# An expert's 129 to 160 tokens in one job, the extra ones on column quarters, and the job loop written out

## The chip, the core and the metric

The kernel runs on one core of a Trainium2 chip. The metric is the device time of one execution in microseconds, as a median of several runs. Every number below comes from those times, from the profile page of one execution, or from a view of its trace. TensorE is called PE, VectorE DVE, ScalarE ACT, GpSimd POOL, and SyncE SP.

## What is computed

A trunk of two layers over 256 tokens of width 1024, all in float32. Each layer has attention in a window beside a Fourier mixing, and then a channel mixer. The first layer's mixer is one dense SwiGLU; the second's is a mixture of eight experts, of which each token takes the two with the highest logits:

```python
logits = (t @ w_router).astype(jnp.float32)
top_vals, top_idx = lax.top_k(logits, TOP_K)            # TOP_K = 2 of 8
top_w = jax.nn.softmax(top_vals, axis=-1)
gates = jnp.sum(jax.nn.one_hot(top_idx, N_EXPERTS, dtype=jnp.float32) * top_w[..., None], axis=1)
for e in range(N_EXPERTS):
    out = out + gates[:, e:e + 1].astype(t.dtype) * swiglu(t, e_gate[e], e_up[e], e_down[e])
# swiglu(h, w_gate, w_up, w_down) = (silu(h @ w_gate) * (h @ w_up)) @ w_down
```

The weights of one expert are 1024 x 3584 for gate and up, 3584 x 1024 for down: 44 MB in 42 granules of 1 MB. 256 tokens with two experts each are 512 assignments, on average 64 an expert.

## The kernel before

Everything is written by hand, engine by engine, with semaphores. Two mixers (`mix`), a dense SwiGLU and the router come first; the change touches only what follows them, the expert layer.

**Jobs.** The router counts how many tokens chose each expert and gives each chosen token a slot. A job is up to 128 slots of one expert. Jobs 0 to 7 are the first 128 tokens of experts 0 to 7; an expert with over 128 gets one more job behind them (`big`, `over`, `before_`), with the same weights read again. The table `jobtab` holds the expert of each job, whether it has more than 64 tokens, and the number of jobs. Every engine loops over the jobs with a `Fori` whose bound it reads from the table, reads with `read_wide` which kind this job is, and takes one of two bodies.

**Gather and scatter.** A job's tokens are picked by a matmul with a 0/1 matrix: `gather` multiplies `hs` (tokens in their order) with `selG`, and the result goes to banks 0 and 1. At the end `scatter` multiplies `selS`, which holds the gates, with the job's result `ysb`, and DVE adds it to `xs` (`add_x`). DVE makes `selG` for the next job (`next_way_in`) and `selS` for this one (`way_back`) during the job. The gather of job n + 1 stands ahead of the last down step of job n, and the scatter of job n - 1 behind strip 0 of job n.

**A large job** (more than 64 tokens, `large`) runs at the accuracy of float32 by three fast matmuls (`mm3`): each granule of weights is split by ACT into `whi` (`split_hi`) and by DVE into `wlo` (`split_lo`), and PE multiplies hi by hi, hi by lo and lo by hi, each 128 x 128 by 128 x 512. That is 12 matmuls for a granule and 504 for a job. The splits have a ring of three. The work goes in four strips of the hidden width (two halves of 512 each, the last strip one): `gu(s)` is gate and up, `act_T(s)` transposes the activations, `down(s)` the down projection. The order is gu(0), scatter of the job before, gu(1), act_T(0) inside it, and then down(s-1), act_T(s), gu(s+1) in turn (`in_order`).

**A small job** (`small`) multiplies in plain float32 straight from the landed granules. Its 64 columns use half of the array, so gate and up, or two k, go to the two column halves: outputs at partitions 0 to 63 and 64 to 127. It has 168 matmuls of 512 columns, each recorded as two.

**Loads.** SP issues the 42 granules of a job in order into 12 places (`PLACE`, `job_loads`); each waits by `w_used` until the place's last reader is done. The first 12 granules of the next job so come while this one is computed.

## Time and profile before

| | |
|---|---|
| median of three runs | 1479.82 us (1472.72, 1479.82, 1479.97) |
| profiled execution: time, span | 1472.96 us, 1471.1 us |
| PE busy | 1360.9 us, 93% |
| PE weight loads | 877.8 us, 60% |
| DVE busy | 645.1 us, 44% |
| ACT busy | 531.5 us, 36% |
| HBM read | 464.81 MB, 317 GB/s over the span |
| mean granted clock of TensorE | 0.978 |

The span is the time from the first to the last instruction; the run's time has 1.9 us more around it. The page's shares are means over the whole program, which has stages of different kinds: two mixers and the dense layer up to about 473 us, then the jobs. The views that matter are therefore those cut by time: busy time of each engine in a window, the timeline of one engine, and the waits of PE inside one job. In an `out<-in` pair the names are those of the buffers: a small job's x and activations lie in `zs`, a large job's in `hT_hi` and `actT`, selections and y in `probs`. The places for granules are `raw`, `side`, `cst`, `posT`, `probsT` and `hT_raw`.

### The profile page before, as it was taken

To read this page: it belongs to the slowest core of one execution; us is meant where nothing else is said; L and a number is where in the kernel's file an instruction comes from. 1 tells how busy PE (TensorE), PEld (TensorE's weight loads), DVE (VectorE), ACT (ScalarE), POOL (GpSimd) and SP (SyncE) were. 2 spreads that over 40 slices of the span, in tenths; PEclk is the share of its full clock that TensorE was granted. 3 is DMA by queue.
4 is the path that set the end of the run, shared out by engine and by line. 5 is a ranking of instruction groups with operands and counts; after the bars stand their busy time and mean duration, and the time that the engine had idled before them with its cause. 6 is when DMAs were issued, how large, how long until landed. Compare 5 with 4: busy or idle time off the path is not lost.

```text
span 1471.1 us, 16933 instructions
## 1 busy us (share of the span) xinstructions
PE 1360.9 (93%) x6252; PEld 877.8 (60%) x6253; DVE 645.1 (44%) x651; ACT 531.5 (36%) x584; POOL 11.5 (1%) x24
## 2 busy tenths in 40 slices
PE   7999999998987998888999999997988999997977
PEld 5777888887775333326788788533324888533323
DVE  5655445446554200106987888300202898300200
ACT  4644443434442000005677677100002677100000
POOL 0010000000000000000000000000000000000000
PEclk9999999999996999999999999999998999999999
DMA  9276555554035999999999779999999989999996
GB/s 338 99 113 219 196 175 196 190 180 157 1 116 230 363 408 412 413 411 410 375 385 411 304 294 410 388 411 409 413 409 412 412 319 410 390 412 408 413 410 267
DMA packets 125289, 466.60 MB, mean 317 GB/s; under 512 B 7447, under 2 KB 9623, under 8 KB 107192
## 3 DMA queue, kind: packets, MB, share of 16 engines
q1 hardware_dynamic: 124112, 462.63, 80.6%
q0 software_dynamic: 1120, 3.25, 1.6%
q8 instruction: 38, 0.62, 0.2%
q14 instruction: 11, 0.09, 0.0%
q10 hardware_dynamic: 8, 0.00, 0.0%
HBM read 464.81 MB, written 1.05 MB: 317 GB/s over the span
## 4 chain that ended last, share of the span: by engine, by line
PE 72%; DMA 19%; DVE 3%; issue 2%; ACT 2%; SPq 2%; ACTq 0%; DVEq 0%
PE bank L504 69%; DMA raw<-in_e_down_dram 6%; DMA raw<-in_e_gate_dram 5%; DMA probsT<-in_e_up_dram 3%; DMA posT<-in_e_gate_dram 3%; DMA side<-in_e_gate_dram 2%; SPq L341 2%; DVE wlo L1273 1%; ACT whi L979 1%; PE bank L853 1%; PE bank L808 1%; PE bank L527 1%; PE bank L698 0%; ACT hT_hi L1017 0%; DVE hT_lo L1273 0%
## 5 line engine op out<-in xcount | busy, mean ns | idle before, releaser
L504 PE MATMUL bank<-whi,hT_hi 128*128 128x512 f32 (+1 forms) x1056 | 367.1, 396 | 18.7 <-DVE hT_lo L1273 6.9
L1273 DVE TENSOR_TENSOR wlo<-raw,whi 128x2048 fp32r<-128x2048 f32 (+1 forms) x124 | 281.4, 2274 | 122.6 <-ACT whi L979 122.1
L504 PE MATMUL bank<-raw,zs 128*64 128x512 f32 x1008 | 285.9, 604 | 15.6 <-DMA raw<-in_e_gate_dram 7.8
L979 ACT ACTIVATE whi<-raw 128x2048 fp32r<-128x2048 f32 x122 | 233.3, 1917 | 134.3 <-PE bank L504 134.3
L504 PE MATMUL bank<-wlo,hT_hi 128*128 128x512 f32 (+1 forms) x720 | 280.2, 389 | 0.0
L1273 DVE TENSOR_TENSOR probs<-bank,zs 64x512 f32<-64x512 f32 x42 | 27.7, 683 | 512.4 <-PE bank L504 392.2
L504 PEld LDWEIGHTS bank<-whi,hT_hi 128*128 128x128 f32 x1056 | 204.0, 193 | 65.6 <-issue 14.5
L504 PE MATMUL bank<-whi,actT 128*128 128x512 f32 x560 | 176.9, 392 | 0.9 <-DVE actT L1273 0.9
L504 PEld LDWEIGHTS bank<-raw,zs 128*64 128x64 f32 x1008 | 86.8, 138 | 137.7 <-issue 108.2
L504 PE MATMUL bank<-side,zs 128*64 128x512 f32 (+1 forms) x416 | 154.1, 593 | 12.3 <-DMA raw<-in_e_gate_dram 5.7
L504 PEld LDWEIGHTS bank<-wlo,hT_hi 128*128 128x128 f32 x720 | 138.6, 192 | 27.0 <-issue 0.7
L504 PE MATMUL bank<-whi,hT_lo 128*128 128x512 f32 (+1 forms) x384 | 147.0, 383 | 0.0
L1184 ACT ACTIVATE zs<-bank 64x512 f32<-64x512 f32 x42 | 25.0, 594 | 319.4 <-PE bank L504 319.4
L504 PEld LDWEIGHTS bank<-whi,actT 128*128 128x128 f32 x560 | 105.2, 188 | 23.9 <-issue 1.1
L1021 ACT ACTIVATE zs<-bank 128x256 f32<-128x256 f32 (+1 forms) x75 | 30.6, 425 | 231.6 <-PE bank L808 187.3
L504 PE MATMUL bank<-wlo,actT 128*128 128x512 f32 x280 | 109.9, 392 | 0.0
L504 PE MATMUL bank<-posT,zs 128*64 128x512 f32 x144 | 77.9, 692 | 14.0 <-DMA side<-in_e_gate_dram 14.0
L504 PE MATMUL bank<-cst,zs 128*64 128x512 f32 (+1 forms) x176 | 79.1, 594 | 8.6 <-DMA raw<-in_e_gate_dram 4.4
L504 PEld LDWEIGHTS bank<-side,zs 128*64 128x64 f32 (+1 forms) x416 | 50.2, 154 | 61.3 <-issue 59.4
L504 PEld LDWEIGHTS bank<-whi,hT_lo 128*128 128x128 f32 x384 | 72.7, 189 | 14.2
L504 PE MATMUL bank<-probsT,zs 128*64 128x512 f32 x144 | 60.8, 642 | 15.1 <-issue 7.9
L504 PE MATMUL bank<-hT_raw,zs 128*64 128x512 f32 x192 | 66.4, 597 | 2.3 <-DMA raw<-in_e_gate_dram 1.5
(167 smaller groups left out, 1108.7 us busy)
## 6 DMA issues: line engine op xcount, KB each, us to landing
raw<-in_e_down_dram SPq DMA_DIRECT2D x90, 1024.0 KB, 13.7
raw<-in_e_gate_dram SPq DMA_DIRECT2D x63, 1024.0 KB, 13.9
side<-in_e_gate_dram SPq DMA_DIRECT2D x36, 1024.0 KB, 14.0
raw<-in_e_up_dram SPq DMA_DIRECT2D x36, 1024.0 KB, 18.1
cst<-in_e_up_dram SPq DMA_DIRECT2D x27, 1024.0 KB, 12.9
side<-in_e_up_dram SPq DMA_DIRECT2D x27, 1024.0 KB, 16.8
probsT<-in_e_up_dram SPq DMA_DIRECT2D x18, 1024.0 KB, 17.4
posT<-in_e_gate_dram SPq DMA_DIRECT2D x18, 1024.0 KB, 18.1
```

The lines of the kernel that those rows point to most:

```text
L341: sp.dma_start(dst, src).then_inc(done, 16)
L504: return nc.tensor.matmul(o, a, b, start=start, stop=stop)
L527: m = nc.tensor.transpose(bank[i][:, k * P:(k + 1) * P], hs[:, t, at_:at_ + P], ident)
L808: m = nc.tensor.transpose(bank[2 + h][:, b * P:(b + 1) * P], down_rows(actg[:, h, :], b), ident)
L853: m = nc.tensor.transpose(bank[6 + h][:, b * P:(b + 1) * P], down_rows(actg[:, h, :], b), ident)
L979: nc.scalar.activation(whi[:, off % SPL, :], src, ACT.Copy).then_inc(hi_ready, count)
L1021: return nc.scalar.activation(o, i, ACT.Copy).then_inc(s, 1)
L1184: nc.scalar.activation(sgate[0:HALFP, h, :], bank[h][HALFP:P, :], ACT.Silu).then_inc(mo.silu, 1)
L1273: return nc.vector.tensor_tensor(o, a, b, op)
```

## The change

A third body, `tailed`, takes experts of 129 to 160 tokens in one job. `jobtab` now holds a kind: 0 up to 64 tokens, 1 up to 128, 2 from 129 to 160. An expert gets a second job only with more than 160 (`FULL`). Slots are numbered by 256 for an expert (`SLOTS`), so that the extra 32 have slots of their own: `selGT` picks them, `selST` brings them back.

The tailed body does what the large one does for 128 tokens, and beside it the extra tokens (up to 32) in plain float32 straight from the landed granules. A stationary tile of 32 tokens fills a quarter of the array's columns, so four matmuls go to the four quarters: gate and up of two halves (`gu_tail`), or two k of two output halves (`down_tail`), with outputs in bank 6 and bank 7 at partitions 0, 32, 64, 96. `gu_tail` of a pair of granules stands ahead of their last use by the main part, `down_tail(d)` ahead of `down_main(d)`. The order of the steps differs from `in_order`: the tail's gather, the scatter of the job before, gu(0), act_T(0), then for each s gu(s), down(s-1), act_T(s). The transposes go to banks 0 and 1 and 6. At the end the tail's y, in four parts, is added by four matmuls of 64 rows each.

The job loop is written out for the first eight jobs on PE, ACT, DVE and SP; a loop under an `If` follows for more. On each engine a job is now `If large`, `Else` with `If tailed`, `Else small`, in that order in the code. Of the large body's and the small body's own matmuls nothing changes. Both selections of a job do their part for the tail in every job (`select_tokens`), the way back only in a tailed one (`ways_back`).

The diff, cut: left out are definitions of semaphores and buffers, the lines of the router that number the slots, and the dispatch on ACT and DVE, which is that of PE.

```diff
--- before.py
+++ after.py
@@ -43,6 +43,9 @@
 SCALE = HEAD ** -0.5
 NJ = 12
 HALFP = P // 2
+QUAR = P // 4
+FULL, SLOTS = P + QUAR, 2 * P
+TAIL_PE, TAIL_ACT, TAIL_DVE = 10, 10, 4
...
         xT = hThi[:].rearrange("p k s -> p (k s)").rearrange("p (k s v) -> p k s v", k=KD, v=2)
+        sgT, actgT = zflat[:, 0:512], zflat[:, 512:1024]
+        xtail = zflat[:, 1024:1280].rearrange("p (k s) -> p k s", k=KD)
...
@@ -429,11 +444,14 @@
             first, rest = range(NSLOT), range(NSLOT, JOBG)
             job_loads(0, weights(0), first)
             njobs = read_jobs(sp)
-            with sp.Fori(0, njobs - 1) as n:
-                job_loads(n, weights(expert_of(n)), rest)
-                job_loads(n + 1, weights(expert_of(n + 1)), first)
-            job_loads(njobs - 1, weights(expert_of(njobs - 1)), rest)
-
+            job_loads(0, weights(0), rest)
+            for n in range(1, NE):
+                job_loads(n, weights(expert_of(n)), range(JOBG))
+            with sp.If(njobs > NE):
+                with sp.Fori(NE, njobs) as n:
+                    w = weights(expert_of(n))
+                    job_loads(n, w, first)
+                    job_loads(n, w, rest)
             for t in range(TT):
@@ -868,6 +886,126 @@
 
                 in_order(gu, down, act_T, act_ready, *around)
 
+            def tailed(n, scatter_last, gather_next, y_free):
+
+                base = n * JOBG + moe_base
+
+                def gu_main(s, q, v):
+
+                    i = GU[s][q] + v
+                    pe.wait_ge(lo_ready, base + i + 1)
+                    ks = 2 if s < 3 else 4
+                    for h in range(HALVES[s]):
+                        for kk in range(ks):
+                            k = ks * q + kk
+                            m = mm3(bank[2 * (1 - v) + h][:], xT[:, k, :, 0], xT[:, k, :, 1],
+                                    *block_of(i % SPL, kk * HALVES[s] + h), k == 0, k == KD - 1)
+                        if v and k == KD - 1 and h < HALVES[s] - 1:
+                            m.then_inc(fh_s, 1)
+                    return m
+
+                def gu_tail(s, q):
+
+                    w = [wait_landed(n, GU[s][q] + v) for v in range(2)]
+                    ks = 2 if s < 3 else 4
+                    for kk in range(ks):
+                        k = ks * q + kk
+                        for v in range(2):
+                            for h in range(HALVES[s]):
+                                at_ = kk * 512 * HALVES[s] + h * 512
+                                row = (2 * v + h) * QUAR
+                                m = mm(bank[6][row:row + QUAR, :], xtail[:, k, :], w[v][:, at_:at_ + 512],
+                                       k == 0, k == KD - 1)
+                    return m
+
+                def gu(s):
+
+                    if s == 0:
+                        pe.wait_ge(xlo_s, n * 2 + 2)
+                        pe.wait_ge(ta_s, n * TAIL_ACT + 1)
+                    gu_main(s, 0, 0)
+                    if s == 0:
+                        y_free()
+                    else:
+                        pe.wait_ge(ta_s, n * TAIL_ACT + 2 * s + 1)
+                    gu_tail(s, 0).then_inc(w_used, 1)
+                    if s:
+                        pe.wait_ge(mo.lo, n * CHUNKS + 2 * s)
+                    gu_main(s, 0, 1).then_inc(w_used, 1)
+                    for q in range(1, len(GU[s])):
+                        m = gu_tail(s, q)
+                        if q == len(GU[s]) - 1:
+                            m.then_inc(tp_s, 1)
+                        for v in range(2):
+                            gu_main(s, q, v).then_inc(w_used, 1)
+
+                def act_T(s):
+
+                    for h in range(HALVES[s]):
+                        pe.wait_ge(mo.act, n * CHUNKS + 2 * s + h + 1)
+                        for b in range(4):
+                            m = nc.tensor.transpose(bank[h if s < 3 else 1][:, b * P:(b + 1) * P],
+                                                    down_rows(actg[:, h, :], b), ident)
+                        m.then_inc(mo.T, 1)
+                    pe.wait_ge(td_s, n * TAIL_DVE + s + 1)
+                    for b in range(4):
+                        m = nc.tensor.transpose(bank[6][:, b * P:(b + 1) * P], down_rows(actgT, b), ident)
+                    m.then_inc(tp_s, 1)
+
+                def down_tail(s, d):
+
+                    i = DN[s][d]
+                    w = wait_landed(n, i)
+                    pe.wait_ge(ta_s, n * TAIL_ACT + 2 * s + 3)
+                    col = (d // 2) * QUAR
+                    for c in range(2):
+                        for kk in range(2):
+                            row = (2 * c + kk) * QUAR
+                            m = mm(bank[7][row:row + QUAR, :], actFT[:, 2 * (d % 2) + kk, col:col + QUAR],
+                                   w[:, (2 * kk + c) * 512:(2 * kk + c + 1) * 512], i == DN[0][0], i == JOBG - 1)
+                    return m
+
+                def down_main(s, d):
+
+                    i, h = DN[s][d], d // 2
+                    pe.wait_ge(lo_ready, base + i + 1)
+                    pe.wait_ge(mo.lo, n * CHUNKS + 2 * s + h + 1)
+                    for kk in range(2):
+                        b = 2 * (d % 2) + kk
+                        for c in range(2):
+                            m = mm3(bank[4 + c][:], actThi[:, h, b, :], actTlo[:, h, b, :], *block_of(i % SPL, 2 * kk + c),
+                                    i == DN[0][0] and kk == 0, i == JOBG - 1 and kk == 1)
+                    m.then_inc(w_used, 1)
+
+                for k in range(KD):
+                    for t in range(TT):
+                        m = mm(bank[2][:, k * QUAR:(k + 1) * QUAR], hs[:, t, k * P:(k + 1) * P], selGT[:, t, :],
+                               t == 0, t == TT - 1)
+                m.then_inc(tp_s, 1)
+                scatter_last()
+                gu(0)
+                act_T(0)
+                for s in range(1, STRIPS):
+                    gu(s)
+                    for d in range(4):
+                        down_tail(s - 1, d)
+                        down_main(s - 1, d)
+                    act_T(s)
+                gather_next(0)
+                pe.wait_ge(mo.lo, n * CHUNKS + CHUNKS)
+                gather_next(1)
+                for d in range(2):
+                    m = down_tail(STRIPS - 1, d)
+                m.then_inc(tp_s, 1)
+                for d in range(2):
+                    down_main(STRIPS - 1, d)
+                pe.wait_ge(ta_s, n * TAIL_ACT + TAIL_ACT)
+                for t in range(TT):
...
@@ -935,10 +1073,20 @@
             mix(1)
             router()
             njobs = read_jobs(pe)
-            with pe.Fori(0, njobs) as n:
-                wide = read_wide(pe, n)
+
+            def job(n):
+
+                kind = read_kind(pe, n)
+
+                def tail_added():
+                    pe.wait_ge(tadd_s, n * 4 + 1)
+
+                def no_tail():
+                    pe.sem_inc(tp_s, TAIL_PE)
+                    pe.sem_inc(tsc_s, 4)
 
                 def scatter_last():
+                    tail_added()
                     pe.wait_ge(yc_s, n * 2 + 2)
                     pe.wait_ge(gst_s, n + 1)
                     scatter(selS, ysb, 4, sca_s)
@@ -951,12 +1099,24 @@
                 def y_free():
                     pe.wait_ge(xadd_s, n * 4 + 4)
 
-                with pe.If(wide == 1):
+                with pe.If(kind == 1):
+                    tail_added()
                     pe.wait_ge(xlo_s, n * 2 + 2)
                     large(n, scatter_last, gather_next, y_free)
+                    no_tail()
                 with pe.Else():
-                    pe.wait_ge(xlo_s, n * 2 + 2)
-                    small(n, scatter_last, gather_next, y_free)
+                    with pe.If(kind == 2):
+                        tail_added()
+                        tailed(n, scatter_last, gather_next, y_free)
+                    with pe.Else():
+                        pe.wait_ge(xlo_s, n * 2 + 2)
+                        small(n, scatter_last, gather_next, y_free)
+                        no_tail()
+            for n in range(NE):
+                job(n)
+            with pe.If(njobs > NE):
+                with pe.Fori(NE, njobs) as n:
+                    job(n)
             pe.wait_ge(yc_s, njobs * 2 + 2)
             pe.wait_ge(gst_s, njobs + 1)
...
+                def silu(s):
+
+                    rows_ = HALVES[s] * QUAR
+                    act.wait_ge(tp_s, n * TAIL_PE + 2 * s + 2)
+                    nc.scalar.activation(sgT[0:rows_, :], bank[6][HALFP:HALFP + rows_, :], ACT.Silu).then_inc(ta_s, 1)
+                    for h in range(HALVES[s]):
+                        strip_done(n, s, h)
+                        nc.scalar.activation(actg[:, h, :], bank[h][:], ACT.Silu).then_inc(mo.silu, 1)
+
+                def actT(s):
+
+                    for h in range(HALVES[s]):
+                        act.wait_ge(mo.T, n * CHUNKS + 2 * s + h + 1)
+                        nc.scalar.activation(actThi[:, h].rearrange("p b s -> p (b s)"), bank[h if s < 3 else 1][:],
+                                             ACT.Copy).then_inc(mo.hi, 1)
+                    act.wait_ge(tp_s, n * TAIL_PE + 2 * s + 3)
...
+                copy(xtail.rearrange("p k s -> p (k s)"), bank[2][:, 0:KD * QUAR], ta_s)
+                start()
+                hi(1)
+                for s in range(STRIPS):
+                    at_ = GU[s][-1] + 2
+                    done = at_ + (3 if s == 0 else 6)
+                    if s == 0:
+                        hi(*range(2, at_ + 2))
+                    silu(s)
+                    hi(*range(at_ + 2, min(done, JOBG)))
+                    actT(s)
+                    if s + 1 < STRIPS:
+                        hi(*range(done, GU[s + 1][-1] + 4))
+                act.wait_ge(tp_s, n * TAIL_PE + TAIL_PE)
+                copy(ytail, bank[7][:], ta_s)
+
             for i in range(2):
                 act.wait_ge(row_s, i + 1)
                 copy(rows[:, 2 * i:2 * i + 2, :].rearrange("p a b -> p (a b)"), bank[2 + i][:], rowc_s)
             njobs = read_jobs(act)
...
-                nc.vector.tensor_scalar(big, count, float(P), None, ALU.is_gt)
-                nc.vector.tensor_scalar(late, place, float(P), None, ALU.is_ge)
+                nc.vector.tensor_scalar(big, count, float(FULL), None, ALU.is_gt)
...
+            def select_tokens(step):
+
+                for t in range(TT):
+                    nc.vector.tensor_scalar(tmpS[:, t * P:(t + 1) * P], iota, gslot[:, 0, t:t + 1], None, ALU.is_equal)
+                    m = nc.vector.tensor_scalar(tmpGT[:, t * QUAR:(t + 1) * QUAR], iota[:, 0:QUAR], gslotT[:, 0, t:t + 1],
+                                                None, ALU.is_equal)
                 step(m)
                 for t in range(TT):
-                    m = nc.vector.scalar_tensor_tensor(out=to[:, t, :], in0=io, scalar=gslot[:, 1, t:t + 1],
-                                                       in1=tmp[:, t * P:(t + 1) * P], op0=ALU.is_equal, op1=ALU.add)
-                m.then_inc(done, 1)
-
...
+                def product(s):
+
+                    rows_ = HALVES[s] * QUAR
+                    dve.wait_ge(ta_s, n * TAIL_ACT + 2 * s + 2)
+                    tt(actgT[0:rows_, :], bank[6][0:rows_, :], sgT[0:rows_, :], ALU.mult).then_inc(td_s, 1)
+                    for h in range(HALVES[s]):
+                        dve.wait_ge(mo.silu, n * CHUNKS + 2 * s + h + 1)
+                        tt(actg[:, h, :], bank[2 + h][:], actg[:, h, :], ALU.mult).then_inc(mo.act, 1)
+
...
+                lo(0)
+                for half in range(2):
+                    x_lo(n, half)
+                lo(1)
+                for t in range(TT):
+                    scattered(t)
+                for s in range(STRIPS):
+                    at_ = GU[s][-1] + 2
+                    done = at_ + (3 if s == 0 else 6)
+                    if s == 0:
+                        lo(*range(2, at_ + 2))
+                    product(s)
+                    lo(*range(at_ + 2, min(done, JOBG)))
+                    actT(s)
+                    if s + 1 < STRIPS:
+                        lo(done)
+                        if s == 0:
+                            ways_back()
+                        lo(done + 1)
+                        if s == 0:
+                            next_way_in()
+                        lo(*range(done + 2, GU[s + 1][-1] + 4))
+                for t in range(TT):
+                    for c in range(2):
+                        dve.wait_ge(tsc_s, n * 4 + 2 * t + c + 1)
+                        add_x((2, 3, 6, 7)[2 * t + c], t, c, tadd_s)
+
             mix(0)
```

## Rows read from the trace of the kernel before

**Rows 1.** Windows, one for each job: busy us of each engine (instructions), clock, DMA share

```profile
core 0: us, PE busy (x) PEld busy (x) DVE busy (x) ACT busy (x) POOL busy (x), PEclk, DMA share, GB/s
473.23:566.46 93.23, 88.98 (x405) 34.06 (x405) 9.80 (x20) 8.66 (x19) 0.00 (x0) 0.96 0.93 370
566.46:676.49 110.03, 90.70 (x404) 33.65 (x405) 13.42 (x24) 13.17 (x22) 0.00 (x0) 0.97 1.02 411
676.49:804.21 127.72, 127.55 (x573) 104.91 (x573) 110.40 (x72) 88.58 (x59) 0.00 (x0) 1.00 0.99 393
804.21:931.89 127.68, 127.52 (x573) 104.55 (x571) 105.90 (x68) 85.27 (x58) 0.00 (x0) 1.00 0.89 346
931.89:1026.99 95.10, 85.40 (x405) 32.25 (x405) 9.80 (x20) 9.79 (x20) 0.00 (x0) 1.00 1.01 401
1026.99:1133.65 106.66, 91.83 (x404) 34.21 (x405) 13.42 (x24) 12.41 (x20) 0.00 (x0) 0.95 1.02 411
...
1359.32:1471.10 111.78, 93.30 (x412) 35.22 (x412) 12.57 (x24) 7.93 (x16) 0.00 (x0) 0.97 0.91 364
```

**Rows 2.** Groups by line: a small job's silu, a large job's copy of gathered x

```profile
L1184 ACT ACTIVATE zs<-bank 64x512 f32<-64x512 f32 x42 | 25.0, 594 | 319.4 <-PE bank L504 319.4
L1159 ACT ACTIVATE hT_hi<-bank 128x512 fp32r<-128x512 f32 x6 | 3.4, 626 | 0.0
```

**Rows 3.** Timeline: start us, us, engine, operation; ends of job 7 and job 8

```profile
1355.42 1.09 ACT L1021 ACTIVATE probs<-bank 128x512 f32<-128x512 f32 x2 [3.21 <-PE bank L504]
1359.32 1.08 PE L504 MATMUL bank<-probsT,zs 128*64 128x512 f32 x1 [3.94 <-issue]
...
1462.44 1.09 ACT L1021 ACTIVATE probs<-bank 128x512 f32<-128x512 f32 x2 [6.78 <-PE bank L504]
1463.65 3.69 PE L504 MATMUL bank<-probs 128*128 128x512 f32 x8 [1.26 <-ACT probs L1021]
```

**Rows 4.** Waits of PE in job 3 (804 to 931 us)

```profile
PE bank L504 <- DVE wlo L1273: 0.2, 1, 0.2
```

**Rows 5.** Timeline of PE in job 1: pairs on column halves, and changes of mode

```profile
566.91 0.59 PE L504 MATMUL bank<-probsT,zs 128*64 128x512 f32 x1
566.94 0.59 PE L504 MATMUL bank<-posT,zs 128*64 128x512 f32 x1
567.34 0.59 PE L504 MATMUL bank<-probsT,zs 128*64 128x512 f32 x1
...
581.83 3.65 PE L504 MATMUL bank<-raw,zs 128*64 128x512 f32 x16 [1.48 <-DMA raw<-in_e_gate_dram]
585.41 3.70 PE L504 MATMUL bank<-probs 128*128 128x512 f32 x8
589.04 3.65 PE L504 MATMUL bank<-raw,zs 128*64 128x512 f32 x16
592.63 1.22 PE L808 MATMUL bank<-cst,probs 128*128 128x128 f32 x8
```

**Rows 6.** Timeline between job 2 and 3 (gather, y copy), and 3 and 4

```profile
795.13 3.74 PE L504 MATMUL bank<-probs,hs 128*128 128x128 f32 x32
804.41 1.09 ACT L1021 ACTIVATE probs<-bank 128x512 f32<-128x512 f32 x2 [0.83 <-PE bank L504]
931.57 0.40 PE L504 MATMUL bank<-whi,actT 128*128 128x512 f32 x1
931.89 0.64 PE L504 MATMUL bank<-probsT,zs 128*64 128x512 f32 x1
```

**Rows 7.** Timeline of job 3 at the end of strip 0; last, its chain

```profile
823.99 1.92 ACT L979 ACTIVATE whi<-raw 128x2048 fp32r<-128x2048 f32 x1 [0.88 <-PE bank L504]
825.94 2.29 DVE L1273 TENSOR_TENSOR wlo<-raw,whi 128x2048 fp32r<-128x2048 f32 x1 [0.51 <-ACT whi L979]
826.59 3.59 PE L504 MATMUL bank<-probs 128*128 128x512 f32 x8
828.15 1.28 DVE L1273 TENSOR_TENSOR probs<-bank,probs 128x512 f32<-128x512 f32 x2
835.78 0.94 PE bank L853 x8
```

**Rows 8.** Timeline of DVE ahead of the first gather: the selection

```profile
461.25 0.48 DVE L1574 TENSOR_SCALAR probs<-probs,small 128x128 f32<-128x128 f32 x2
461.77 0.61 DVE L1577 SCALAR_TENSOR_TENSOR probs<-probs,small 128x128 f32<-128x128 f32 x2
```

**Rows 9.** First matmul of jobs 1 and 5; last, the chain at job 2's start

```profile
566.46 0.61 PE L504 MATMUL bank<-probsT,zs 128*64 128x512 f32 x1 [0.37 <-DMA posT<-in_e_gate_dram]
1026.99 1.08 PE L504 MATMUL bank<-probsT,zs 128*64 128x512 f32 x1 [3.98 <-issue]
673.97 1.11 issue
```

138 lines of the change are left out of this document (105 added, 33 removed).

## Prediction, made blind

> **What bounds the kernel now.** I read the window view first, one window for each job of the expert layer, because the change touches nothing else of weight [rows 1]. The nine windows run from the first matmul of a job to the first of the next. Which is which follows from the shapes of their instructions: 573 matmul records are a large job, about 405 a small one, so the order is small, small, large, large, small, small, large, small, small. Two things bound them. A large job keeps PE busy for 127.52 of 127.68 us and leaves DMA at a share of 0.89. A small job has PE busy for 85 to 93 us, but lasts up to 111.78 us with DMA at 1.01 to 1.02 and about 411 GB/s: there the weights are the limit. A small job behind a large one takes 95.10 us, since 12 of its 42 granules have landed ahead; behind a small one it takes 106 to 112.
>
> Eight experts and nine jobs: one expert has two. The counts of group sizes say the same, 42 silus of a small job (7 each, so 6 jobs) and 6 copies of a gathered x (2 each, so 3 large ones) [rows 2]. Which expert it is, the routing of the reference tells, worked out with its inputs: 30, 38, 118, 143, 20, 30, 89, 44 tokens. Expert 3 has 143, so job 3 takes 128 and job 8, the last, takes 15, reading all 42 MB of the same weights again. 143 lies between 129 and 160, so after the change job 3 is of kind 2 and job 8 is gone: small, small, large, tailed, small, small, large, small.
>
> **What goes.** Job 8, the last one. I measure it between two equal points. When job 7 has ended, ACT copies its y at 1355.42; when job 8 has, at 1462.44 [rows 3]. The difference is 107.02 us. What follows the second copy (scatter, four additions, the store) follows the first one then, 8.7 us to the span's end. Job 7 loses nothing by having no follower: its granules are ahead of job 8's in the queue. Half-clock matmuls at 1359.32 and a gap of 3.94 us ahead of them are in the 107 and go too [rows 3].
>
> **What job 3 gains, on PE.** A large job has no idle PE: in job 3 it waited 0.2 us in all [rows 4]. So every us that the tail adds to PE is on the path, until the sum would reach what DMA needs, and that is less already. Six terms.
>
> (1) *Tail matmuls.* Gate and up: strips 0 to 2 have 4 quarters of 8 matmuls (2 k, gate and up, 2 halves), that is 12 blocks of 8, each matmul on its own 32 columns of the array; strip 3 has 2 blocks of 8, but with one half only, so two column quarters. Down: 14 granules of 4 matmuls. In all 168. Two at a time on column halves is what a small job does: records of the two start 0.03 us apart and repeat each 0.43 us [rows 5], and an fp32 matmul has two records (16 for 8 matmuls in the rows), so a pair costs 0.86 us. If four on quarters overlap like two on halves, four cost 0.86 us too. But PE's instructions then follow one another twice as fast: 16 (a weight load and a matmul per record) in 0.86 us is 53 ns each. The fastest run of instructions among these rows is the gather: 32 records with their loads in 3.74 us, the last record 0.28 us long, so one each 0.112 us and an instruction each 56 ns [rows 6]. I take the slower, 8 x 0.112 = 0.90 us for four. Gate and up: 12 x 2 x 0.90 = 21.6, and strip 3 2 x 4 x 0.86 = 6.9; down 14 x 0.90 = 12.6. Sum 41.1. The bounds: 0.855 for four gives 20.5 + 6.9 + 12.0 = 39.4; 1.71 for four (quarters no better than pairs) gives 41.0 + 6.9 + 23.9 = 71.8.
>
> The Trainium skill weighs in here: "TensorE: Matmul & The Clock Gate", Part 3, measured 3.07 times for four tiles in rows and 2.38 for three in columns, not the full factor. The small job's pairs have the full factor of two [rows 5], so here trace and page differ. By 3.07 four matmuls would cost an estimated 3.42 / 3.07 = 1.11 us and the 38 groups of four 8 us more; the sum goes without it.
>
> (2) *Switches between full and split array.* 14 blocks for gate and up and 13 for down (the last two lie together), each entered and left: 54. Their price from job 1: 8 pairs are 3.42 us by the pitch of 0.427 us, but from 581.83 to 585.41 it is 3.58, the scatter behind it (4 matmuls, 3.42) takes 3.63, the next block 3.59 [rows 5]. So 0.16 to 0.21 us, 0.185 as mean: 54 x 0.185 = 10.0 us. From below 0.09 us (931.57 to 931.89, less the 0.23 of an fp32r matmul [rows 6]), 4.9 us; from above 0.21, 11.3.
>
> "TensorEngine Tiling (Array Packing)", Key Properties, in the Trainium skill says that changing the tiling mode drains the engine. The rows agree and put a price on it; it speaks against so many small blocks, not against the change as a whole.
>
> (3) *Start of the job.* New and ahead of everything is the gather of the 32 extra tokens, 16 matmuls of 2 records on the same stationary tiles as the gather of 128, which took 3.74 us [rows 6]; I take 3.7 (from below 16 x 2 x 32 columns alone, under 1 us; the loads are the same though). Then `scatter_last` stands ahead of gu(0) instead of behind it, and it waits for the copies of the last y. On ACT these are now behind the copy of the tail's x, which waits for that gather: 0.38 + 1.09 us and the hops [rows 3, 6], about 2.0 us in which PE has nothing. Queued behind them on ACT is granule 1's split, on DVE the additions: y_free comes some 0.7 us after gu_main(0,0) has ended. Sum 6.4 us; from below 3, from above 10.
>
> (4) *act_T(0) right behind gu(0).* In a large job gu(1)'s first pair of granules lies between. Job 3 shows the latency: gu(0) ends at 826.59, the products start at 828.15, behind the split of 825.94, and take 0.64 each [rows 7]. A tail product of 0.68 us goes first now, so the last is done 3.5 us behind gu(0), and of that the transposes of the first half hide 0.5: 3.1 us idle. In later strips down(s-1), 11 us of matmuls, lies between, and nothing shows.
>
> (5) *Tail transposes*, 16 of 0.12 us (8 take 0.94 [rows 7]): 1.9 us. (6) *Tail scatter*, 4 matmuls of half the rows: 1.7 us if the halves overlap as column halves do, 3.4 if not; with a switch and the copy of ytail, which two down granules (5.5 us) hide, 2.2 us.
>
> Sum: 41.1 + 10.0 + 6.4 + 3.1 + 1.9 + 2.2 = 64.7 us, so job 3 goes from 127.7 to 192.4 us.
>
> **What is hidden.** ACT and DVE get 8 more operations of 0.6 to 0.7 us a strip at most, and their splits (1.92 and 2.29 us for a granule [rows 7]) are spread over 4.6 us of PE for each instead of 2.74; in job 3 they are busy 85 and 106 us of 127.7 [rows 1], so cover grows. If it were gone, each would cost its own length. DMA stands still some 90 us of job 3; job 4 finds its 12 granules as before. SP's queue has the same 42 loads a job, with no wait added; POOL has no work here. The second selection (`ways_back`, `select_tokens`) doubles some 2 us of DVE in the large and small jobs; in job 3 of before, where it had 0.2 us of PE idle behind it, I allow 1 us in each of two large jobs. Ahead of the first gather it lengthens the one stretch where all wait for DVE: four more operations of 0.3 us and a link, about 1 us [rows 8]. Together +3.
>
> **The loop written out.** Behind a small job the next body lies next in the code; a large or tailed one must be jumped over, as before. The rows show what a jump can cost: PE stood 3.98 us at 1026.99 and 3.94 at 1359.32 though its data was there, 0.37 at 566.46, and nothing visible behind large jobs, where queued matmuls cover it [rows 3, 9]. The first gap is in a job that DMA bounds, so it isn't on the path. At the start of job 2 a gap of 1.11 us with no releaser stands ahead of DVE's first step [rows 9], and job 6 begins in the same way; a fall-through may save it: -2 us for two. The tail may meet up to 4 us of such a gap on each side of job 3, since two jumps follow one another there: bound +8. "Runtime: NRT & Kernel Launch", Instruction fetch mechanics, of the Trainium skill says that a taken branch out of the fetched window breaks the prefetch and that unrolling helps; here the jumps stay, only longer, and the sum takes nothing from it.
>
> **The total.** 1471.1 - 107.0 + 64.7 + 3 - 2 = 1429.8 us of span, and 1.9 us for what lies around it (1472.96 against 1471.1): 1431.7. The profiled run stands 6.9 us under the median of 1479.82, two of three runs being there; nothing in the trace tells which group the changed kernel will be in, so I add half, 3.4: 1435.1.
>
> **The rivals.** (A) *Quarters no faster than pairs.* For it: the trace has no four streams of moving data at once. Against: two streams cost nothing over one. It adds 71.8 - 41.1 = 30.7 us: 1466, still under before. (B) *Slower: quarters take turns.* If each tail matmul held the array for its own 0.86 us, 168 of them cost 143.6, 102 us over the sum: 1538. It decides from the point where the tail eats up the 107 us, that is 41 + 41 = 82 us for 168, or 0.49 us each; pairs are at 0.43. Against it: pairs overlap fully [rows 5], so nothing but the third and fourth would have to break it, and A's price is the likelier end. (C) *A wait in place of the job*: several code fetches in the tailed body, or a splitter that stalls each block, cost 10 to 25 us: 1445 to 1460. Large jobs with 1146 PE records ran without one [rows 1, 4], the tailed body has some 1,900. (D) *It doesn't do what it says*: the count on the chip isn't between 129 and 160, nine jobs stay, and only the unrolling is left: 1476 to 1483.
>
> **How the numbers follow.** Forecast 0.70, A 0.10, B 0.03, C 0.14, D 0.03. The forecast's own range: below, the terms at their low ends are 39.4 + 4.9 + 3 + 3.1 + 1.9 + 1.7 = 54.0, 10.7 us under the sum, and without the 3.4: 1421; above, switches 1.3, start 3.6, scatter 1.7, two jumps 8 and the other half of the offset 3.5 are 18 more: 1453. With C and A, 1421 to 1467. Within 0.5% (1472.4 to 1487.2) is no change, which is about what a measurement of this kernel can tell: D, 0.03, and a little of A. Slower: B, 0.03. Faster: 0.93.
>
> **What would show it.** Eight windows in place of nine, and a job 3 of some 192 us with PE busy nearly throughout. Records of tail matmuls (bank from zs, 128*32) in fours that start together, pitch 0.43 to 0.47 us: step 1; pitch 0.86 is A. Gaps of 0.2 us at each block: step 2. Scatter about 6 us behind the last job's end: step 3. A PE gap of 3 us behind gu(0), product by DVE as releaser: step 4. Job 7 of 95 us and 8.7 us behind its y copy: what goes. The prediction is wrong if nine jobs remain, or if PE in job 3 has idle time that no step names.

## The result, and the profile after

The changed kernel takes 1483.11 us (median of 20 runs, 1480.31 to 1491.02) against 1475.16 us (20 runs, 1472.51 to 1482.71) for the kernel before beside it: a ratio of 1.0055 [1.0041, 1.0068]. It is 0.55% slower, just over what a measurement of this kernel can tell, where 1435.1 us and "faster by over 0.5%" with 0.93 were predicted; the time is 16 us above the range too. Executions of one kernel fall into two groups some 6 to 7 us apart, and in the profiles this difference arises ahead of the jobs: the gather for job 0 starts at 462.0 to 463.9 us in eight of them and at 467.5 to 470.0 in six.

The page of after, its span, its line of queues that fetch code, and the chain by engine (before: 38 packets, 0.62 MB and 11, 0.09; issue 2%):

```profile
span 1481.1 us, 15654 instructions
...
q8 instruction: 74, 1.21, 0.4%
q14 instruction: 45, 0.37, 0.1%
...
PE 78%; DMA 10%; issue 5%; DVE 3%; ACT 2%; SPq 1%; ACTq 0%; DVEq 0%
```

The windows of after, one for each job, columns as in [rows 1]. The first begins 1.0 us early, with ScalarE's copy of x; PE's first matmul of job 0 is at 477.42. The last one is the stretch behind the start of job 3:

```profile
core 0: us, PE busy (x) PEld busy (x) DVE busy (x) ACT busy (x) POOL busy (x), PEclk, DMA share, GB/s
476.46:581.81 105.35, 89.37 (x405) 33.93 (x405) 10.30 (x24) 10.21 (x22) 0.00 (x0) 0.92 0.93 369
581.81:683.64 101.83, 90.02 (x404) 33.39 (x405) 13.88 (x28) 12.37 (x20) 0.00 (x0) 0.94 1.01 403
683.64:823.30 139.66, 128.98 (x573) 105.66 (x573) 110.49 (x75) 86.73 (x58) 0.00 (x0) 0.96 0.96 377
823.30:1030.01 206.71, 190.88 (x965) 123.59 (x965) 113.60 (x83) 92.66 (x71) 0.00 (x0) 0.94 0.59 214
1030.01:1134.43 104.42, 89.34 (x405) 33.98 (x405) 10.28 (x24) 8.58 (x18) 0.00 (x0) 0.92 0.94 371
1134.43:1234.93 100.50, 89.00 (x404) 33.97 (x405) 13.89 (x28) 12.37 (x20) 0.00 (x0) 0.97 1.02 411
1234.93:1379.68 144.75, 129.26 (x572) 105.84 (x573) 106.99 (x72) 85.53 (x59) 0.00 (x0) 0.95 0.92 363
1379.68:1473.62 93.94, 88.72 (x405) 33.68 (x405) 10.28 (x24) 7.92 (x16) 0.00 (x0) 0.97 0.85 336
823.30:835.00 11.70, 10.20 (x36) 8.40 (x37) 1.45 (x1) 4.64 (x5) 0.00 (x0) 0.50 0.01 1
```

Eight windows, so the ninth job is gone, and the 965 records of the fourth are the tailed job. But large jobs last 139.66 and 144.75 us, where job 2 of before took 127.72 [rows 1] and its job 6 130.54 (1133.65 to 1264.19), with PE busy for about the same 129: 10.7 and 15.5 us are idle. A large job without idle PE was a step of the working [rows 4]. The idle time stands at the end of the windows, at the change of job. The chain of after there (start us, us, what):

```profile
813.47 9.83 issue
1018.45 11.55 issue
...
1365.04 14.65 issue
```

Timeline of PE in after at the start of job 3:

```profile
813.07 0.40 PE L522 MATMUL bank<-whi,actT 128*128 128x512 f32 x1
823.30 7.03 PE L522 MATMUL bank<-probs,hs 128*128 128x32 f32 x32 [9.83 <-issue]
831.82 3.75 PE L522 MATMUL bank<-probs 128*128 128x512 f32 x4 [1.50 <-issue]
```

```profile
PE bank L522 <- issue: 64.5, 7, 14.6
```

What is between the instructions shows when the trace is asked for the line of a branch. After, the two tests of the kind (duration ns min/median/max, first and last start), and under them the kernel before, its test of `wide` and its loop's end:

```profile
L1102 PEldq COMPARE_BRANCH  x10: 68/6150/6837, 468.8 to 1368.0; - x10
L1108 PEldq COMPARE_BRANCH  x7: 68/4688/7497, 472.4 to 1374.8; - x7
```

```profile
L954 PEldq COMPARE_BRANCH  x12: 75/190/3487, 468.3 to 1358.7; - x12
L938 PEldq COMPARE_BRANCH  x9: 85/218/6084, 562.6 to 1458.9; - x9
```

A branch takes PE's sequencer 0.07 to 0.25 us as a rule in before, and three of 21 took 3.5 to 6.1 us: the one into job 0, and two of the nine back edges of the loop, 6.08 and 6.04 us, each at the end of a small job that followed a large one. In after 15 of 18 took 3.5 to 7.5 us. All of PE's branches, the five of the dense layer's loop (0.9 us) with them, sum to 86.0 us against 19.8.

The same branches take ScalarE and VectorE 0.04 to 0.07 us each. That does not make them free on ScalarE: at the start of six jobs it is idle for 2.8 to 5.8 us with "issue" in after, and for 0.8 us at most in before. One of the six:

```profile
569.66 0.66 ACT L1181 ACTIVATE zs<-bank 128x256 f32<-128x256 f32 x2 [5.75 <-issue]
```

### The profile page after: what moved, and what is told of

Its sections match the earlier page's. It is cut to its first block, busy times and chain, and to the rows that moved or that the text cites. A ratio compares the mean times of both kernels' runs of the same rounds, so it can differ in the third digit from the quotient of the medians.

```text
span 1481.1 us, 15654 instructions
## 1 busy us (share of the span) xinstructions
PE 1337.4 (90%) x6240; PEld 864.6 (58%) x6241; DVE 647.1 (44%) x680; ACT 527.1 (36%) x576; POOL 11.4 (1%) x24
## 4 chain that ended last, share of the span: by engine, by line
PE 78%; DMA 10%; issue 5%; DVE 3%; ACT 2%; SPq 1%; ACTq 0%; DVEq 0%
PE bank L522 75%; DMA probsT<-in_e_up_dram 3%; DMA posT<-in_e_gate_dram 3%; DMA side<-in_e_gate_dram 2%; DVE wlo L1490 2%; SPq L356 1%; DMA raw<-in_e_down_dram 1%; DMA raw<-in_e_gate_dram 1%; ACT whi L1139 1%; PE bank L826 1%; PE bank L545 1%; PE bank L871 0%; PE bank L716 0%; ACT hT_hi L1177 0%; PE bank L947 0%
## 5 line engine op out<-in xcount | busy, mean ns | idle before, releaser
L522 PE MATMUL bank<-raw,zs 128*64 128x512 f32 (+1 forms) x1008 | 261.9, 597 | 4.3 <-DMA raw<-in_e_down_dram 4.3
L1490 DVE TENSOR_TENSOR probs<-bank,zs 64x512 f32<-64x512 f32 x35 | 22.6, 679 | 441.2 <-PE bank L522 342.3
L522 PE MATMUL bank<-side,zs 128*64 128x512 f32 (+2 forms) x416 | 145.4, 592 | 4.7 <-ACT zs L1181 2.0
L522 PEld LDWEIGHTS bank<-raw,zs 128*64 128x64 f32 (+1 forms) x1008 | 76.9, 132 | 110.3 <-issue 92.0
L1344 ACT ACTIVATE zs<-bank 64x512 f32<-64x512 f32 x35 | 20.8, 593 | 298.5 <-PE bank L522 298.5
L522 PE MATMUL bank<-probsT,zs 128*64 128x512 f32 (+1 forms) x144 | 61.9, 681 | 62.5 <-issue 53.2
L522 PE MATMUL bank<-posT,zs 128*64 128x512 f32 (+1 forms) x144 | 79.0, 727 | 12.1 <-DMA side<-in_e_gate_dram 12.1
L522 PEld LDWEIGHTS bank<-probsT,zs 128*64 128x64 f32 (+1 forms) x144 | 16.3, 150 | 103.6 <-issue 89.0
L522 PEld LDWEIGHTS bank<-side,zs 128*64 128x64 f32 (+2 forms) x416 | 46.0, 148 | 50.2 <-issue 50.0
L522 PE MATMUL bank<-cst,zs 128*64 128x512 f32 (+2 forms) x176 | 73.8, 593 | 1.5 <-DMA raw<-in_e_gate_dram 1.5
## 6 DMA issues: line engine op xcount, KB each, us to landing
raw<-in_e_down_dram SPq DMA_DIRECT2D x80, 1024.0 KB, 11.3
side<-in_e_gate_dram SPq DMA_DIRECT2D x32, 1024.0 KB, 10.8
raw<-in_e_up_dram SPq DMA_DIRECT2D x32, 1024.0 KB, 12.3
posT<-in_e_gate_dram SPq DMA_DIRECT2D x16, 1024.0 KB, 10.8
```

The source lines that it names most:

```text
L522: return nc.tensor.matmul(o, a, b, start=start, stop=stop)
L1344: nc.scalar.activation(sgate[0:HALFP, h, :], bank[h][HALFP:P, :], ACT.Silu).then_inc(mo.silu, 1)
L1490: return nc.vector.tensor_tensor(o, a, b, op)
```

## The experiments

The theory, F: a taken branch to code that PE's instruction buffer does not hold waits until this code has been fetched, some 6 us while the weights stream; matmuls that are queued cover a part of the first one, and nothing covers a second one right behind it. Before's loop of two bodies stays in the buffer, or nearly so; eight written-out copies of three bodies never are in it. The rivals, by the letters of the expectations: U, that writing out the loop is the cause; T, that the tail is; S, that it is something other than the branches, so that the time stays without them; J, that the number of branches costs and not what they jump over; and that the other engines' fetches are to blame.

The kernel before beside these runs took 1472.91 to 1473.91 us.

**One part alone: the tail in the loop.** The eight copies go back into one loop on all four engines; the three bodies stay.

```diff
-            for n in range(NE):
+            with pe.Fori(0, njobs) as n:
                 job(n)
-            with pe.If(njobs > NE):
-                with pe.Fori(NE, njobs) as n:
-                    job(n)
```

> The changed kernel with its job loop back as a loop on PE, ACT, DVE and SP; the tailed body stays. Theory F (code fetch): each jump on PE to code that isn't in its buffer costs 4 to 5 us when no queued matmuls cover it, and the changed kernel pays 9.8, 11.6 and 14.7 us of idle PE ahead of jobs 3, 4 and 7 for 2, 3 and 3 jumps. In a loop each job has one jump more (back to the top), and the body of some 4,100 PE instructions is longer than before's 2,100, so the gaps become about 14, 16, 19 us, and jobs 2 and 6 get one: 15 to 30 us slower than the changed kernel, 1495 to 1515. Theory U (it is the written-out code itself, run once and never found again): the gaps shrink to before's 0 to 4 us and the time falls to 1430 to 1445.

1486.39 us, ratio 1.0076 [1.0047, 1.0106]: U falls, and writing the loop out is not what made after slow by itself; three bodies in a loop are as slow. F's range began at 1495, and the size was off because some boundaries hit: the issue gaps are fewer and longer, two of 18.5 us between small jobs and one of 12.3 behind the tailed one. PE's test of `kind == 1`, and PE's waits for ScalarE's copy of x in that run:

```profile
L1099 PEldq COMPARE_BRANCH  x10: 78/210/6783, 475.8 to 1373.5; - x10
PE bank L519 <- ACT zs L1175: 21.3, 5, 10.7
```

The second line is no wait of PE for its own code. The copy that PE waits for at the start of job 7 (10.72 us, to 1386.79) stands behind 18.25 us in which ScalarE is idle with "issue" while its branches take 0.04 to 0.06 us. Before has 7.0 us of such waits in 4, the longest 3.1. So in this run PE's jumps do not account for all of the loss; a part comes over ScalarE.

**The other part alone: the loop written out, no tail.** Before with nine jobs, eight of them written out.

```diff
-            with pe.Fori(0, njobs) as n:
+
+            def job(n):
                 wide = read_wide(pe, n)
...
+            for n in range(NE):
+                job(n)
+            with pe.If(njobs > NE):
+                with pe.Fori(NE, njobs) as n:
+                    job(n)
```

> The kernel before with its job loop written out on all four engines, no tailed body, nine jobs, order large, small. Theory F: what counts is jumps out of the buffer. Large to large jumps over a small body (one jump), large to small two, small to small one over a large body. If each is 4 to 5 us: 4 us ahead of job 3, 9 ahead of jobs 4 and 7, so 15 to 25 us slower than before, about 1495. Theory T (the gaps come with the tailed body's size or its added semaphore steps): within 5 us of before.

1505.30 us, ratio 1.0217 [1.0192, 1.0241]: 32 us slower than before, more than F's 15 to 25, and T falls. PE's test of `wide` has a median of 5986 ns instead of 190, and PE's gaps:

```profile
PE bank L507 <- issue: 31.8, 6, 9.4
```

By F, each half of the change alone takes PE's code out of its buffer.

**No branch at all.** After, with the kinds of the eight jobs fixed when it is built (it holds for these inputs alone).

```diff
+        KINDS = [0, 0, 1, 2, 0, 0, 1, 0]
...
+            if KINDS and isinstance(n, int):
+                bodies[KINDS[n]]()
+                return
...
-                kind = read_kind(pe, n)
...
-                with pe.If(kind == 1):
+                def large_():
...
+                dispatch(pe, n, (1, 2, 0), {0: small_, 1: large_, 2: tailed_})
```

> The changed kernel with the kinds of the first eight jobs fixed when it is built (small, small, large, tailed, small, small, large, small): no kind is read and no branch taken among them, PE's code is one straight line. The tail's work is all there. It computes the same for these inputs only. Theory F: all of 9.8, 1.5, 11.6 and 14.7 us of PE gaps go, and the half-clock matmuls behind them: 1435 to 1442. Rival S (the gaps come from the added semaphore steps between jobs, the increments of what a body leaves out and the waits on them): they stay, 1475 to 1485.

1434.51 us (1430.46 to 1437.30), ratio 0.9726 [0.9703, 0.9749]. That is the predicted time to 0.6 us, and 48.6 us under after with the same matmuls and loads: S falls. Since the branches of all engines are gone here, this run alone does not say whose they were; the runs on PE alone below do. Its windows:

```profile
480.80:571.72 90.92, 87.08 (x405) 33.08 (x405) 10.29 (x24) 8.91 (x19) 0.00 (x0) 0.98 0.95 378
571.72:682.11 110.39, 87.64 (x405) 33.82 (x405) 13.88 (x28) 13.09 (x22) 0.00 (x0) 1.00 1.02 411
682.11:810.46 128.35, 127.52 (x573) 104.88 (x574) 110.46 (x75) 86.80 (x58) 0.00 (x0) 1.00 0.99 391
810.46:1003.67 193.21, 188.93 (x965) 121.50 (x963) 111.68 (x81) 92.58 (x71) 0.00 (x0) 0.96 0.64 236
1003.67:1095.09 91.42, 86.93 (x406) 32.78 (x405) 12.02 (x27) 8.06 (x17) 0.00 (x0) 0.98 0.98 388
1095.09:1205.03 109.94, 87.65 (x404) 33.82 (x405) 13.88 (x28) 13.02 (x22) 0.00 (x0) 1.00 1.02 411
1205.03:1335.04 130.01, 129.17 (x572) 105.80 (x572) 106.98 (x72) 84.56 (x57) 0.00 (x0) 0.99 0.98 388
1335.04:1427.48 92.44, 85.59 (x405) 32.46 (x405) 10.28 (x24) 9.02 (x18) 0.00 (x0) 1.00 0.92 368
```

Taken from after's windows job by job, the first one from 477.42: +13.5, -8.6, +11.3, +13.5, +13.0, -9.4, +14.7, +1.5, in sum 49.5, less 3.4 by which after began its jobs earlier: the 46.1 us between the spans. Five windows that end in far jumps are 11 to 15 us longer. The two small jobs that come behind a small job are *shorter* in after: they are bound by DMA (a share of 1.02), and DMA went on loading through the gap ahead of them, so they give 9 us back each. That is why 86 us of branches cost 48.6: 64.5 us of them are seen as gaps of PE, since queued matmuls cover the rest, the matmuls at the lower clock add to it, and 18 us come back from DMA.

**The buffer filled with code that never runs.** Before, and between its large and its small body, on PE alone, a third body that is never taken, of 490 matmuls; then the same with 8.

```diff
                 with pe.Else():
-                    pe.wait_ge(xlo_s, n * 2 + 2)
-                    small(n, scatter_last, gather_next, y_free)
+                    with pe.If(wide == 2):
+                        for _ in range(490):
+                            mm(bank[7][:, 0:P], ident, ident, True, True)
+                    with pe.Else():
+                        pe.wait_ge(xlo_s, n * 2 + 2)
+                        small(n, scatter_last, gather_next, y_free)
```

> The kernel before, loop and nine jobs as they are, with a third body on PE alone between large and small: 490 plain matmuls (1,960 instructions) that no job takes. Nothing more is executed than one compare and its jump. Theory F: the loop no longer fits in PE's buffer, gaps of about 5 us for each of the two to three jumps open ahead of jobs 3, 4 and 7, and 5 us ahead of 2 and 6: 20 to 45 us slower than before. Theories U and S: as before, within 3 us.

> The kernel before with the same extra never-run branch on TensorE between the large and the small body as in the run with 490 dead matmuls, but with 8 dead matmuls in it: the number of branches a small job takes is the same as there, the loop's code is almost as short as before's. Theory F (what costs is the fetch of code that TensorE's loop no longer holds): the time of the kernel before, 1470 to 1482 us, and most branch records 0.1 to 0.3 us. Rival J (what costs is one more taken branch for each small job, whatever it jumps over): near the run with 490, 1490 to 1500 us.

With 490: 1497.89 us, ratio 1.0176 [1.0142, 1.0210]. With 8: 1478.29 us, ratio 1.0031 [1.0010, 1.0052]. J falls: the same branches, and 19.6 us between them. The code queue q8 moved 66 packets with 490 and 38 with 8, as in before. The test of `wide`, the new test and the end of the loop, with 490, and then the last two with 8:

```profile
L954 PEldq COMPARE_BRANCH  x12: 78/200/6593, 468.5 to 1380.9; - x12
L958 PEldq COMPARE_BRANCH  x6: 4967/6665/10649, 472.2 to 1381.4; - x6
L938 PEldq COMPARE_BRANCH  x9: 88/6001/6174, 566.5 to 1483.6; - x9
```

```profile
L958 PEldq COMPARE_BRANCH  x6: 205/262/3369, 472.1 to 1363.8; - x6
L938 PEldq COMPARE_BRANCH  x9: 85/218/6169, 565.9 to 1463.5; - x9
```

The first line separates distance from residence. It holds job 1's jump over the large body, over the same code as in before: 6.59 us here at 573 us, 0.22 us in before. What differs is only what else is in the loop. With 490, 13 of 27 branches took over 3 us, with 8 it was 4: the two into job 0, and the back edges at the end of jobs 4 and 7, which are long in before too.

**The price by itself.** The straight line with the tail, and ahead of each of the jobs 1 to 7 one taken branch over 490 dead matmuls on PE; then two.

```diff
             for n in range(NE):
+                for _ in range(1 if n else 0):
+                    with pe.If(njobs == NJ - 1):
+                        for _ in range(490):
+                            mm(bank[7][:, 0:P], ident, ident, True, True)
                 job(n)
```

> The disputed cost by itself: the straight line with the tail (1434.5 us; kinds fixed when it is built, for these inputs alone), and ahead of each of the jobs 1 to 7, on TensorE alone, one taken branch over 490 matmuls that never run. Theory F: each branch record about 6 us, of which the queued matmuls cover some 3: 7 x 2.8 to 4 = 20 to 28 us, 1455 to 1463 us. What the prediction assumed (jumps hidden behind queued matmuls, or about 1 us each): 1434 to 1442.

> The same with two such branches in a row ahead of each of the jobs 1 to 7. The queue's cover is used up by the first, so the second is seen whole: another 7 x 6 = 42 us, less what the small jobs make up because they wait on DMA anyway (four of the seven are small): 1480 to 1505 us. After itself takes 12 long branches at these boundaries and took 1483. If a second branch costs no more than a first: 1475 to 1485.

One: 1445.06 us, ratio 0.9808 [0.9777, 0.9840], 10.6 us over the straight line. Two: 1485.63 us, ratio 1.0080 [1.0050, 1.0110], another 40.6. The branches, with one and then with two:

```profile
L1137 PEldq COMPARE_BRANCH  x7: 4158/6047/6104, 563.7 to 1337.4; - x7
```

```profile
L1137 PEldq COMPARE_BRANCH  x14: 3664/6645/7495, 563.2 to 1374.0; - x14
```

PE's gaps by issue are 15.7 us in 6 (the longest 3.9) and 69.2 us in 8 (10.6). So a first far jump of 6.05 us leaves a gap of 2 to 4 us and costs 10.6 / 7 = 1.5 us by the medians. From PE's first matmul of job 0 to the end of the span it is 954.2 us in the straight line and 968.8 with seven jumps, 2.1 us each. Both are less than the 2.8 to 4 that I expected; that small jobs bound by DMA make some of it up is the likely reason. A second one in a row costs 5.8 us, by the medians (40.6 / 7) and by that stretch (1009.7 us with fourteen). This comes near after: it takes twelve long branches at five boundaries, in twos and threes, and its 1483.11 us are within 2.6 of the run with fourteen.

**Before without branches.** The nine jobs in a straight line, kinds fixed in the same way.

```diff
-            with pe.Fori(0, njobs) as n:
-                wide = read_wide(pe, n)
-                with pe.If(wide == 1):
+            for n in range(len(KINDS)):
+                if KINDS[n]:
```

> The kernel before with the nine jobs in a straight line, the kinds (two small, two large, two small, large, two small) fixed when it is built, which holds for these inputs alone; nothing else is left out. Theory F: before's own branches are 19.8 us on TensorE, of which three are long (3.5, 6.1, 6.0), so the straight line is 3 to 9 us faster: 1465 to 1472 us. The straight line with the tail took 1434.5, so this gives what the tail itself is worth, 31 to 38 us; the prediction's sum had 45.4 for it. If before's loop cost nothing, 1473 to 1476.

1475.27 us, ratio 1.0002 [0.9982, 1.0021]: before's branches cost nothing that can be measured (the interval leaves 3 us either way), its two late gaps [rows 3, 9] stand ahead of small jobs behind a small one, which DMA bounds [rows 1]. My 3 to 9 us were wrong. The tail is then worth 1475.27 - 1434.51 = 40.8 us, with an interval of the straight line with the tail of some 3.4 us either way. The expectation says that the prediction had 45.4 for it; that was a slip, its terms give 107.0 - 64.7 - 3 = 39.3.

**A version that beats both.** Each body reads the kind of the next job at its start and jumps straight to that job's body at its end, so one far jump is left of one to three:

```diff
+            def go(n, kind, locs):
...
+                hinted(eng.br_eq(kind, order[0], name(n, order[0]), f"{tag}_not{n}_{len(seen)}"), order[0])
...
+                hinted(eng.br_eq(kind, order[1], name(n, order[1]), f"{tag}_not{n}_{len(seen)}"), order[1])
...
+                hinted(eng.br(name(n, order[2])), order[2])
...
+            go(0, read_kind(eng, 0), {})
+            for n in range(NE):
+                for k in order:
+                    with nc.body(name(n, k), parent=top, valid_engines=[eng.engine]):
...
+                            kind = read_kind(eng, n + 1)
...
+                        bodies_of(n)[k]()
+                        if n < NE - 1:
+                            go(n + 1, kind, locs)
```

> The kernel after with the same three bodies for each of the eight jobs, but each body ends by reading the next job's kind and jumping straight to that body: at most one far jump from job to job on TensorE, ScalarE and VectorE, where after takes one to three. Theory F: of after's 86 us of TensorE branches about 7 x 6 = 42 us stay, and 2.8 to 4 us of each are seen at the seven boundaries, as at the single-jump boundaries of the written-out loop without the tail: 1435 + 20 to 28 = 1455 to 1463 us, which is faster than before. Rival (what costs is that the code is never in the buffer, however it is reached, or the reading of the kind): 1478 to 1488, as after.

1457.55 us, ratio 0.9869 [0.9834, 0.9904], as F expected. Then the jump is announced by a branch prefetch hint at the start of the body (`hinted` leaves it out while `HINTS` is false):

```diff
-        HINTS = False
+        HINTS = True
...
                     if k in locs:
                         ins.branch_hint(locs[k])
...
                             if HINTS:
                                 with eng.If(kind == order[0]):
                                     locs[order[0]] = eng.mark_branch_hint_location()
```

> The run with one jump from job to job, with a branch prefetch hint besides: at the start of a body each engine reads the next job's kind, takes one of three short local branches and announces there the far jump that will be taken at the body's end. Theory F with a hint that is heeded: the far jumps on TensorE fall from about 6 us to under 1 us each and the time comes to that of the straight line, 1435 to 1445 us. If the hint does nothing, the time of the run without it (1455 to 1463) plus up to 2 us for the local branches.

> The run with one announced jump (1444.5 us), but on TensorE alone: ScalarE and VectorE keep after's nested branches over the bodies. If TensorE's fetches alone set the time, as its branch records say (86 us there, 1 us on ScalarE and VectorE), 1443 to 1448 us. Rival: the gaps of 3 to 6 us that ScalarE shows at the start of a job in after, put down to its issue, are fetches as well and hold back the copy of x that TensorE waits for: 1452 to 1465 us.

> The run with one announced jump from job to job, with the end mended too: the last job's body announces its exit and jumps over the loop for a ninth to eleventh job itself, where the run before it took two unannounced jumps on TensorE there (3.93 and 4.91 us) and the last scatter then stood 5.83 us after the matmul before it. Theory F: 3 to 5 us less than the 1444.5 us of that run, 1439 to 1442. If those two jumps lay beside the last DMAs anyway: 1443 to 1446.

With the hint 1444.47 us, ratio 0.9804 [0.9762, 0.9846]; with direct jumps and hints on PE alone 1443.45 us, 0.9796 [0.9766, 0.9825], the same, so with PE's jumps announced the branches of ScalarE and VectorE do not set the time (in the loop with three bodies, above, ScalarE's did hold PE); with the end announced too 1437.88 us (1436.34 to 1442.90), 0.9756 [0.9732, 0.9780]. This last kernel still chooses the bodies at run time, as after does, and is 45 us faster than after and 3.4 us behind the straight line. The gaps by issue that PE has left are 5.8 us, the longest 2.3. Its jumps, first the test for a small body and then that for a large one:

```profile
L337 PEldq COMPARE_BRANCH  x8: 83/245/5823, 473.1 to 1333.6; - x8
L340 PEldq COMPARE_BRANCH  x3: 72/344/3570, 676.8 to 1200.9; - x3
```

Three jumps still take 3.6 to 5.8 us in spite of their hint (at 677, 1092 and 1334 us); why these three was not tried.

## Why the prediction was wrong, step by step

**What goes: right.** In the straight line the last copy of y starts at 1426.26 and the span ends at 1435.0, 8.7 us later as the working had it; eight jobs are left.

**What job 3 gains: right in sum, with a term missing.** 192.4 us predicted, 193.21 measured in the straight line. Two fours and the switches around them, in its timeline:

```profile
824.23 0.40 PE L541 MATMUL bank<-whi,hT_hi 128*128 128x512 f32 x1
824.56 0.62 PE L541 MATMUL bank<-probsT,zs 128*32 128x512 f32 x2
824.57 0.62 PE L541 MATMUL bank<-posT,zs 128*32 128x512 f32 x2
825.01 0.60 PE L541 MATMUL bank<-probsT,zs 128*32 128x512 f32 x2
...
826.41 0.51 PE L541 MATMUL bank<-whi,hT_hi 128*128 128x512 f32 x1
826.76 0.40 PE L541 MATMUL bank<-wlo,hT_hi 128*128 128x512 f32 x1
```

Term 1: records of four quarters start together and repeat each 0.43 us, the low bound (0.86 us for four), not the 0.90 that I took from the gather; rivals A and B fall. Term 2: the way in costs 0.10 us (824.23 to 824.56, less 0.23). The way out costs about 0.13 (1.85 us from 824.56 to 826.41, less 1.72) and another 0.12 ahead of the second main matmul (0.35 us from 826.41 to 826.76, less 0.23). That is 0.35 us a block where I had 0.37, or 9.5 us in all against 10.0. The start of the job and act_T(0), from the same timeline:

```profile
810.46 4.21 PE L541 MATMUL bank<-probs,hs 128*128 128x32 f32 x32
816.16 5.67 PE L541 MATMUL bank<-probs 128*128 128x512 f32 x8 [1.50 <-issue]
821.27 0.80 PE L541 MATMUL bank<-whi,hT_hi 128*128 128x512 f32 x1
...
855.19 1.98 PE L966 MATMUL bank<-cst,probs 128*128 128x128 f32 x8 [2.78 <-DVE probs L1508]
```

Term 3: from 810.46 to 821.27 is 10.8 us, less 3.6 for the scatter that stands elsewhere in a large job: 7.2 against 6.4, since the scatter behind the short idle time ran slower (5.67 us). Term 4: 2.78 against 3.1, with the releaser as predicted.

The missing term is the clock behind that idle time, which the working put at nothing:

```profile
856.97 1.06 PE L971 MATMUL bank<-cst,zs 128*128 128x128 f32 x4
857.68 0.78 PE L541 MATMUL bank<-whi,hT_hi 128*128 128x512 f32 x1
```

The granted clock is 0.50 from 855 to 861 us, after 2.78 us without a matmul. The eight transposes take 1.78 us instead of 0.9, the tail's four 0.71 instead of 0.4 to 0.5, and the twelve matmuls behind them 4.55 instead of 2.9: some 2.8 us. With 1.7 us less in term 1, 0.8 us less in terms 2 and 4 together and 0.8 us more in term 3 this gives within 0.3 us the 65.5 us that job 3 gained, against 64.7. So the sum came out because errors cancel.

**What is hidden** stayed hidden: large jobs take 128.35 and 130.01 us, in before 127.72 and 130.54. That the straight line's median is within 0.6 us of the forecast is in part luck: 3.4 us of the forecast are half of an offset that no step of it explains.

**The loop written out: the step that failed.** It said "the jumps stay, only longer, and the sum takes nothing from it", gave -2 us for fall-throughs, and put "up to 4 us of such a gap on each side of job 3" as a bound of +8. The runs show 48.6 us (after against the straight line). Three things in it were wrong. First, it read the two gaps of 4 us [rows 3, 9] as what a jump costs and the other starts as jumps covered by queued matmuls. Those other jumps were not covered, they were cheap: 0.07 to 0.25 us, because their target was still in the buffer. One question to the trace, the branch lines above, would have said so. Second, it took the price to depend on the jump, while it depends on whether the code was there; written out, the target of a jump never is, and five of the seven boundaries pay, not two. (The other two, from a small job to a large one, fall through, as the prediction said: 0.07 and 0.08 us.) Third, jumps in a row do not share the cover: behind a large job the gap was 9.83 us, where I had written that queued matmuls cover it.

The numbers for it stood in [rows 1]. A large job has 573 matmul records and 573 weight loads, a small one 405 and 405: 1956 for both bodies, and about 2,060 with the register, semaphore and branch records of PE's sequencer (75 in job 3, 39 in job 5). The tailed body has 2 x 965 more. The Trainium skill, "Runtime: NRT & Kernel Launch", Instruction fetch mechanics, gives TensorE a buffer of 2048 instructions; I cited that section for its remark on unrolling and did not use this figure. By it before's loop is right at the edge, and a loop with the tailed body is far over it. The traces agree in so far as before has 18 short branches of 21 and two long back edges of nine, and the run with 490 dead matmuls has 13 long ones of 27. Where between some 2,100 and 4,000 instructions the branches turn long, no run shows. The section's advice, to unroll because branches are dear, does not carry over to this loop: unrolled bodies that still branch took 2.2% more than the loop.

**The rivals.** C (a wait in place of the job, "several code fetches in the tailed body", 1445 to 1460, 0.14) named the mechanism, but in the wrong place and at a fifth to a half of the size: within the tailed body code streams without a gap, and it is the jumps between bodies that wait. D (1476 to 1483, 0.03) has nearly the time that came, by chance: its condition, nine jobs, did not hold, and nine jobs with the loop written out took 1505.30 us. The forecast's own bounds allowed the jumps 8 us.

## What to carry to other kernels

Before adding a body to a loop that branches, or writing such a loop out, count the instructions of its busiest engine against what its buffer holds, and ask the trace how long the branches take now. The change of a price, from 0.2 to 6 us each, is seen nowhere in busy times. Where a jump must be far, make it one jump, decided early and announced at the start of the code ahead of it; and look at whether the job behind it is bound by DMA, which gives the gap back, or by the engine that jumped.

## What the runs showed of the hardware

A far jump on PE took 3.4 to 7.7 us, and twice 10.6 us in the loop with 490 dead matmuls. The second of two in a row was about 1.3 us longer than the first (7.4 against 6.05), and with DMA near idle (a share of 0.05) a second or third one took 4.7 us. The code queue q8 shows the fetches: 47 packets of 16 KB in the straight line, 59 with seven jumps, 72 with fourteen. ScalarE and VectorE took 0.04 to 0.15 us for the same branches, but in the runs with a tailed body ScalarE stood idle with "issue" at the starts of jobs, for up to 5.8 us in after and up to 18 us with the three bodies in a loop. After the long gaps of after PE ran at the lower clock level for 3 to 13 us (0.50 from 823 to 836 us), which makes a gap dearer than its length. Four matmuls on column quarters overlap fully at 0.43 us a record.
